# A hybrid attention block on one core: projection pieces of the next unit dealt to the steps by twos

## The chip, the cores and the metric

The kernel runs on one core of one Trainium2 chip. The metric is the device time of one execution in microseconds (us), as the median of several runs; less is better. Five engines work side by side, each on its own list of instructions and in the order of that list, tied together by semaphores: TensorE (PE, matmuls and transposes; PEld its weight loads), VectorE (DVE), ScalarE (ACT), GpSimd (POOL) and SyncE (SP, which here only issues DMAs).

## The reference

One layer of a streaming encoder on 1024 frames of width 1024, all in float32:

```
h = RMSNorm(x)
a_q, a_k, a_v, b_q, b_k, b_v, c_q, c_k, c_v, c_f, gates = split(h @ w_in)
o_a = differential attention   (4 heads, two score maps each, values 128 wide)
o_b = chunked band attention   (8 heads, own chunk and 8 chunks before it)
o_c = forgetting attention     (8 heads, causal, cumulative log-forget bias)
x = x + (sum over branches of sigmoid(gate) * (o @ w_br)) @ w_out
x = x + SwiGLU(RMSNorm(x));   out = RMSNorm(x)
```

Every attention is: scores = q k^T plus a bias, softmax over the keys, then times v.

## The kernel before

The program has four blocks one after the other: norm, attention, merge of the branches, feed-forward. Only the attention block is touched (76 to 764 us of the span). float32 products are made of three float32r matmuls of a high and a low part: `three_passes` (L193 to L197) issues hi*hi (L195), hi*lo (L196) and lo*hi (L197), each 128x128 by 128x512.

**Units and steps.** The attention has 12 units, four per branch: units 0 to 3 are branch A, 4 to 7 branch B, 8 to 11 branch C. A unit is one pair of score maps (a pair of heads in B and C, the two maps of one head in A), and it runs in 16 steps, each one block of 128 queries of one of the two maps (`place_of`, L72). Later steps have more keys: 1 to 8 tiles of 128 keys in A and C, at most 5 in B. TensorE's list for one unit is:

```python
for s in range(STEPS + 1):
    if s + 2 < STEPS:
        score(b, c, s + 2, last)
    if s in turns:
        turn_probs(b, c, s)
    next_pieces(pieces_at[s])
    if s >= 2 and s % 2 == 0:
        if b == 0:
            times_v_a(c, s // 2 - 1)
        else:
            times_v_bc(b, c, s // 2 - 1)
```

So step s opens with the scores for step s+2 (L1103, L1104, in C a mask matmul L1106). Then come the transposes of step s's probabilities (L1132; in A only in odd steps, because there two maps are mixed first), then some pieces of projection, and in even steps the product with the values (L1148 and L1150 in A, L1166 and L1167 in B and C).

**What a step's transposes wait for.** The scores of step s+2 are read by VectorE (`read_scores`, L950), which adds the bias and takes the row maximum; ScalarE makes the exponential and the row sum (L812). VectorE takes the reciprocal (L981, in A L992) and the rows are scaled: in B and C the odd steps on VectorE (L984), the even steps on ScalarE (L819); in A VectorE mixes the two maps (`mix_maps`, L997). Only then can TensorE transpose them. The transposes go through two PSUM banks; ScalarE copies each chunk out as the high part (L830 in A, L832 in B and C), VectorE subtracts for the low part (L968, L971).

In its step s VectorE's list is: read the scores of step s+2; make ready the rows of step s+1 (in A, in even steps, mix the maps of steps s and s+1); the low part of step s's transposes; the output of an earlier group (L1008, L1018). ScalarE's list is: the evacuation of a projection group if one is due; output copies; the high part of step s's transposes; in odd steps of B and C the scaling for step s+1; the exponential of step s+2. So the rows of step s+1 are made ready behind the read of the scores of step s+2.

**Pieces.** While a unit runs, TensorE also projects the next unit's k, q and v. That is three slabs of weights by two halves of the frames: six groups, each four pieces, each piece six matmuls of 512 columns (two of the eight k-tiles, three passes). Four of the 24 pieces come before step 0; `PIECES_AT` (L119) says how many go to each step 0 to 16, one list per branch. The last unit has a list of its own. Groups are accumulated in PSUM banks `PROJ_BANKS` = (3, 6, 1, 6, 6, 6); the first piece of a group waits until the bank's previous group is out:

```python
if part == 0 and not (isinstance(unit, int) and unit == 0):
    same = [x for x in range(g) if PROJ_BANKS[x] == PROJ_BANKS[g]]
    pe.wait_ge(proj_out, 6 * unit + (same[-1] + 1 if same else 0))
```

The evacuation (ScalarE L789 to L793 and VectorE L912 to L921, for v ScalarE's L787 alone) stands in those two engines' lists at the steps that `EVAC_AT` (L124) names, before their other work of that step on ScalarE, and in B and C also on VectorE. The split of the next weights is at the steps of `SPLIT_AT` (L129).

Of the kernel before, what the change touches and what calls it, by code (L numbers as in the profile page):

```python
# [103 lines left out]
def halves_of(n):  # L104
# [12 lines left out]
PIECES_BEFORE_V = 2  # L117

PIECES_AT = [  # L119
# [3 lines left out]
]  # L123
EVAC_AT = [  # L124
# [2286 lines left out]
```

## Time and profile before

| | |
|---|---|
| median of 3 runs | 1960.1 us (1957.95 to 1961.31) |
| profiled execution | 1959.0 us, its span 1956.7 us |
| TensorE busy | 1885.1 us, 96% of the span, 9286 matmuls |
| TensorE weight loads | 1580.9 us, 81% |
| VectorE busy | 1136.1 us, 58% |
| ScalarE busy | 815.3 us, 42% |
| DMA | 133.24 MB, mean 68 GB/s |

The profile shows one execution. The device time of that execution is 2.3 us above its span. A matmul of 512 columns is listed with about 0.39 us, but the next one starts 0.23 us later: they overlap, so in the rows below the distance between two starts is the cost, not the listed duration. In a row of the timeline the columns are: start in us from the span's start, listed duration in us, engine, line, operation, output and inputs, shape, count; then in brackets the idle time of the engine before it and what ended it.

### The profile page before, as it was taken

To read this page: it belongs to the slowest core of one execution; us is meant where nothing else is said; L and a number is where in the kernel's file an instruction comes from. 1 tells how busy PE (TensorE), PEld (TensorE's weight loads), DVE (VectorE), ACT (ScalarE), POOL (GpSimd) and SP (SyncE) were. 2 spreads that over 40 slices of the span, in tenths; PEclk is the share of its full clock that TensorE was granted. 3 is DMA by queue.
4 is the path that set the end of the run, shared out by engine and by line. 5 is a ranking of instruction groups with operands and counts; after the bars stand their busy time and mean duration, and the time that the engine had idled before them with its cause. 6 is when DMAs were issued, how large, how long until landed. Compare 5 with 4: busy or idle time off the path is not lost. (4 is left out here: it accounts for less than half of the span.)

```text
span 1956.7 us, 27365 instructions
## 1 busy us (share of the span) xinstructions
PE 1885.1 (96%) x9286; PEld 1580.9 (81%) x9286; DVE 1136.1 (58%) x2161; ACT 815.3 (42%) x1519; POOL 259.8 (13%) x285
## 2 busy tenths in 40 slices
PE   5999999999999998999999999999999999999996
PEld 3888888888888887888888878777888888888885
DVE  5466666656676676224332247787566655666556
ACT  5455656666776676223331122433222322223223
POOL 2311111111111100000000000033111221112213
PEclk9999999999999999999999999999999999999998
DMA  7423222221323212113112131102211212112112
GB/s 239 127 69 83 57 78 68 79 72 49 86 55 87 70 44 92 54 48 92 43 37 81 48 120 57 44 22 66 63 43 43 64 46 61 43 43 64 49 37 97
DMA packets 145232, 133.24 MB, mean 68 GB/s; under 512 B 7316, under 2 KB 130324, under 8 KB 142856
## 3 DMA queue, kind: packets, MB, share of 16 engines
q1 hardware_dynamic: 142936, 131.77, 22.7%
q10 hardware_dynamic: 2224, 0.56, 0.1%
q8 instruction: 38, 0.62, 0.1%
q14 instruction: 34, 0.28, 0.0%
HBM read 109.17 MB, written 16.06 MB: 64 GB/s over the span
## 5 line engine op out<-in xcount | busy, mean ns | idle before, releaser
L195 PE MATMUL ps<-h_hi,w_hi 128*128 128x512 f32 x1104 | 447.1, 405 | 10.0 <-DVE w_lo L1405 4.7
L197 PE MATMUL ps<-h_hi,w_lo 128*128 128x512 f32 x1104 | 432.9, 392 | 0.0
L196 PE MATMUL ps<-h_lo,w_hi 128*128 128x512 f32 x1104 | 432.8, 392 | 0.0
L195 PEld LDWEIGHTS ps<-h_hi,w_hi 128*128 128x128 f32 x1104 | 209.1, 189 | 52.0 <-DVE w_lo L1405 4.8
L197 PEld LDWEIGHTS ps<-h_hi,w_lo 128*128 128x128 f32 x1104 | 208.5, 189 | 45.9
L196 PEld LDWEIGHTS ps<-h_lo,w_hi 128*128 128x128 f32 x1104 | 209.2, 189 | 38.0
L1992 DVE TENSOR_TENSOR residual<-residual,ps 128x512 f32<-128x512 f32 x240 | 161.8, 686 | 113.0 <-PE ps L197 104.8
L751 POOL TENSOR_TENSOR w_lo<-w_raw,w_hi 128x256 fp32r<-128x256 f32 x138 | 102.2, 772 | 549.6 <-ACT w_hi L778 514.5
L1893 ACT ACTIVATE w_hi<-bias 128x512 fp32r<-128x512 f32 x60 | 37.8, 630 | 294.4 <-POOL bias L1769 239.3
L1769 POOL TENSOR_TENSOR bias<-w_raw 128x512 f32<-128x512 f32 x20 | 25.8, 1289 | 997.7 <-DVE act_lo L2006 577.2
L195 PE MATMUL ps<-w_down_hi,act_hi 128*128 128x512 f32 x352 | 139.0, 395 | 13.4 <-DVE act_lo L2144 7.5
L197 PE MATMUL ps<-w_down_hi,act_lo 128*128 128x512 f32 x352 | 137.6, 391 | 0.0
L196 PE MATMUL ps<-w_down_lo,act_hi 128*128 128x512 f32 x352 | 137.5, 391 | 0.0
L950 DVE CUSTOM_DVE_ANT_0 probs_bc<-ps,bias 128x640 f32<-128x640 f32 (+7 forms) x128 | 90.5, 707 | 66.2 <-PE ps L1104 28.2
L832 ACT ACTIVATE probs_tb_hi<-ps 128x384 fp32r<-128x384 f32 (+2 forms) x192 | 81.9, 461 | 51.8 <-PE ps L1132 50.0
L971 DVE TENSOR_TENSOR probs_tb_lo<-ps,probs_tb_hi 128x384 fp32r<-128x384 f32 (+2 forms) x192 | 93.5, 515 | 15.8 <-ACT probs_tb_hi L832 14.8
L1103 PE MATMUL ps<-k_stack,q_stack 128*128 128x320 f32 (+5 forms) x288 | 97.6, 343 | 0.6 <-DMA k_stack<-k_stack 0.6
L1373 ACT ACTIVATE gate_sigmoid<-ps 128x512 f32<-128x512 f32 x46 | 27.4, 598 | 165.6 <-PE ps L197 165.5
L1104 PE MATMUL ps<-k_stack,q_stack 128*128 128x320 f32 (+5 forms) x288 | 95.1, 334 | 0.0
L195 PE MATMUL ps<-h_hi,w_lo 128*128 128x512 f32 x240 | 93.4, 389 | 0.0
L196 PE MATMUL ps<-h_lo,w_lo 128*128 128x512 f32 x240 | 93.4, 389 | 0.0
L195 PEld LDWEIGHTS ps<-w_down_hi,act_hi 128*128 128x128 f32 x352 | 66.2, 188 | 33.1 <-issue 12.8
(286 smaller groups left out, 3837.7 us busy)
## 6 DMA issues: line engine op xcount, KB each, us to landing
w_raw<-in_w_in SPq DMA_DIRECT2D x60, 512.0 KB, 3.8
w_raw<-in_w_gate_up SPq DMA_DIRECT2D x44, 512.0 KB, 3.8
k_stack<-k_stack SPq DMA_DIRECT2D x24, 512.0 KB, 6.0
w_down_raw<-in_w_down SPq DMA_DIRECT2D x11, 1024.0 KB, 4.9
x_all<-in_x SPq DMA_DIRECT2D x8, 512.0 KB, 8.2
bias<-bias_a_scratch SPq DMA_DIRECT2D x4, 1024.0 KB, 5.8
heads_bc_scratch<-heads_out SPq DMA_DIRECT2D x8, 512.0 KB, 2.9
bias<-neg_c_scratch SPq DMA_DIRECT2D x4, 1024.0 KB, 5.2
```

What stands on the lines that cost most here:

```text
L195: nc.tensor.matmul(out, w_hi, x_hi, start=first, stop=False)
L196: nc.tensor.matmul(out, w_hi, x_lo, start=False, stop=False)
L197: return nc.tensor.matmul(out, w_lo, x_hi, start=False, stop=last)
L751: last = nc.gpsimd.tensor_tensor(w_lo[part], w_raw[part], w_hi[part].bitcast(F32), ALU.subtract)
L832: nc.scalar.activation(turned_place(ptb_hi, b, i, m, tile, size), turn_bank[lc % 2][:, 0:size * P].rearrange("p (t q) -> p t q", q=P), ACT ...
L950: nc.vector.tensor_tensor_reduce(out=row_view(probs_of(b, s)[:, 0:n * P], n), in0=scores_view(s, n), in1=row_view(window, n), scale=-1.0, ...
L971: nc.vector.tensor_tensor(turned_place(ptb_lo, b, i, m, tile, size), turn_bank[lc % 2][:, 0:size * P].rearrange("p (t q) -> p t q", q=P), ...
L1103: nc.tensor.matmul(dst, q, k_st[:, par, 2 * m, keys], start=True, stop=False)
L1104: last_one = nc.tensor.matmul(dst, q, k_st[:, par, 2 * m + 1, keys], start=False, stop=not diagonal)
L1373: nc.scalar.activation(sig[:, half, :], src, ACT.Sigmoid).then_inc(sig_done, 1)
L1893: nc.scalar.activation(c_hi[n], raw[n], ACT.Copy).then_inc(high, 1)
L1992: nc.vector.tensor_tensor(res[:, t, cols], res[:, t, cols], src, ALU.add).then_inc(added, 1)
```

## The change

`PIECES_AT` gets other numbers. Each list still adds up to 20 and nothing else in the program differs: the same instructions, the same waits, the same steps of evacuation and split. Every step now has two pieces, that is a run of twelve projection matmuls, or none.

```diff
 PIECES_AT = [
-    [2, 2, 2, 2, 1, 1, 1, 1, 0, 0, 2, 1, 1, 1, 1, 2, 0],
-    [3, 2, 1, 1, 1, 2, 0, 1, 1, 2, 0, 1, 1, 2, 0, 2, 0],
-    [2, 1, 2, 2, 1, 2, 2, 1, 1, 1, 0, 1, 0, 2, 0, 2, 0],
+    [2, 2, 2, 2, 2, 0, 2, 0, 0, 0, 2, 2, 0, 2, 0, 2, 0],
+    [2, 2, 2, 2, 0, 2, 0, 2, 0, 2, 0, 2, 0, 2, 0, 2, 0],
+    [2, 2, 2, 2, 0, 2, 2, 0, 2, 0, 0, 2, 0, 2, 0, 2, 0],
 ]
```

The lists stand for A, B and C, for steps 0 to 16. They are used by units 0 to 10 (four units of A, four of B, three of C).

## Rows read from the trace of the kernel before

**Rows 1.** The page: busy time of each engine.

```profile
PE 1885.1 (96%) x9286; PEld 1580.9 (81%) x9286; DVE 1136.1 (58%) x2161; ACT 815.3 (42%) x1519; POOL 259.8 (13%) x285
```

**Rows 2.** Waits of TensorE, 76 to 765: total us, times, longest.

```profile
PE ps L1132 <- ACT probs_bc L819: 4.8, 3, 3.3
PE ps L1132 <- DVE probs_a L997: 4.1, 4, 1.2
...
```

**Rows 3.** Windows: length, busy time per engine, PEclk = granted clock, DMA.

```profile
76.00:302.00 226.00, 221.38 (x1232) 191.88 (x1233) 144.99 (x343) 129.63 (x270) 37.95 (x54) 1.00 0.27 73
...
714.00:764.00 50.00, 43.36 (x275) 38.81 (x274) 37.62 (x107) 34.88 (x78) 1.44 (x2) 0.93 0.09 32
```

**Rows 4.** Timeline of TensorE in unit 2, branch A, steps 7 to 13.

```profile
216.75 0.60 PE L1132 MATMUL ps<-ident_r,probs_a 128*128 128x128 f32 x4
...
218.58 0.34 PE L1103 MATMUL ps<-k_stack,q_stack 128*128 128x384 f32 x1
...
221.99 0.77 PE L1132 MATMUL ps<-ident_r,probs_a 128*128 128x128 f32 x5 [0.90 <-DVE probs_a L997]
222.51 0.45 PE L1103 MATMUL ps<-k_stack,q_stack 128*128 128x448 f32 x1
...
227.48 0.37 PE L1103 MATMUL ps<-k_stack,q_stack 128*128 128x448 f32 x1
...
235.00 0.93 PE L1132 MATMUL ps<-ident_r,probs_a 128*128 128x128 f32 x7
```

**Rows 5.** Timeline of VectorE in the same unit, steps 7 to 12.

```profile
218.63 0.34 DVE L1008 SCALAR_TENSOR_TENSOR heads_out<-ps,rinv,o_low 128x128 f32<-128x128 f32 x1
219.66 0.96 DVE L950 CUSTOM_DVE_ANT_0 probs_a<-ps,bias 128x768 f32<-128x768 f32 x1 [0.69 <-PE ps L1104]
...
221.05 0.89 DVE L997 SCALAR_TENSOR_TENSOR probs_a<-probs_a,ratio 128x640 f32<-128x640 f32 x1
...
233.31 1.15 DVE L997 SCALAR_TENSOR_TENSOR probs_a<-probs_a,ratio 128x896 f32<-128x896 f32 x1
```

**Rows 6.** Timeline of TensorE in unit 4, branch B, steps 5 to 10.

```profile
323.99 0.60 PE L1132 MATMUL ps<-ident_r,probs_bc 128*128 128x128 f32 x4
...
335.60 0.71 PE L1132 MATMUL ps<-ident_r,probs_bc 128*128 128x128 f32 x5
336.34 0.50 PE L195 MATMUL ps<-h_hi,w_hi 128*128 128x512 f32 x1
...
339.19 0.30 PE L1103 MATMUL ps<-k_stack,q_stack 128*128 128x320 f32 x1
```

**Rows 7.** Timeline of VectorE in unit 4, steps 4 to 9.

```profile
322.37 0.66 DVE L984 TENSOR_SCALAR probs_bc<-probs_bc,rinv 128x512 f32<-128x512 f32 x1
...
335.59 0.69 DVE L921 SCALAR_TENSOR_TENSOR q_stack<-ps,q_stack 64x512 fp32r<-64x512 f32 x1
```

**Rows 8.** Timeline of ScalarE in unit 4, step 9.

```profile
334.27 0.59 ACT L792 ACTIVATE q_stack<-ps 64x512 fp32r<-64x512 f32 x1
```

**Rows 9.** Timeline of TensorE in unit 9, branch C, steps 5 to 10.

```profile
613.66 0.60 PE L1132 MATMUL ps<-ident_r,probs_bc 128*128 128x128 f32 x4
...
622.94 0.47 PE L195 MATMUL ps<-h_hi,w_hi 128*128 128x512 f32 x1
...
624.41 0.30 PE L1103 MATMUL ps<-k_stack,q_stack 128*128 128x320 f32 x1
...
625.09 0.77 PE L1132 MATMUL ps<-ident_r,probs_bc 128*128 128x128 f32 x5
...
631.70 0.71 PE L1132 MATMUL ps<-ident_r,probs_bc 128*128 128x128 f32 x5
```

**Rows 10.** Timeline of VectorE in unit 9, step 4.

```profile
612.14 0.87 DVE L984 TENSOR_SCALAR probs_bc<-probs_bc,rinv 128x512 f32<-128x512 f32 x1
```

**Rows 11.** Timeline of ScalarE in unit 9, steps 7 and 9.

```profile
624.21 0.83 ACT L819 ACTIVATE probs_bc<-probs_bc,rinv 128x640 f32<-128x640 f32 x1 [0.69 <-DVE rinv L981]
...
630.36 0.83 ACT L819 ACTIVATE probs_bc<-probs_bc,rinv 128x640 f32<-128x640 f32 x1 [0.18 <-DVE rinv L981]
```

## The prediction

> **What bounds the kernel now.** I read the page's busy times first: TensorE is busy in 96% of the span, VectorE in 58%, ScalarE in 42% [rows 1]. Then the waits of TensorE in the attention block, the only part touched: the largest are 4.8 us for rows that ScalarE scales (3.3 of it one wait, in the last unit, whose list of pieces is not changed) and 4.1 us in four waits for VectorE's mix, one per unit of A [rows 2]. So there is little idle time to win, and the block's time is TensorE's work as long as the other engines have each step's rows ready. The timelines are read last, for how close they come to not being ready: the end of the releasing instruction against the start of the transposes. These starts repeat from unit to unit of a branch (four units of A, four of B, the three of C with changed pieces), so one unit stands for each.
>
> **The price of a piece.** A run of six behind transposes takes 624.41 - 622.94 = 1.47 us [rows 9], a run of twelve 339.19 - 336.34 = 2.85 [rows 6]. The second six cost 1.38, the first 0.09 more. That 0.09 belongs to whatever follows transposes: scores of 448 columns are listed with 0.45 behind transposes and 0.37 elsewhere [rows 4]. A run that leaves a step hands its 0.09 to the scores or the value product. I count the joining of runs at nothing; if the 0.09 went with the run, see the first rival.
>
> **What moves.** The work is the same, and so are all evacuation and split steps. Only the sums of pieces at each step differ, by one at most. Where the new list is one ahead, TensorE does everything 1.38 later there, where it is one behind, up to 1.47 earlier, unless a wait stops it. What matters is an even-numbered step that loses its piece while the odd step before it gains one. The scores that open the even step come 1.38 later; VectorE reads them before it makes ready the next step's rows (its list is in order); yet TensorE, with its sum of pieces level again, comes to those rows no later than before. The slack there is eaten by 1.38. From the end of the rows to the transposes that wait for them it takes 0.05 (a mix ends at 221.05 + 0.89 = 221.94, its transposes start at 221.99) [rows 4, 5].
>
> **Branch A, step 13** (step 11 has 2 for 1, step 12 none for 1). The mix before it ended at 233.31 + 1.15 = 234.46, the transposes began at 235.00 [rows 4, 5]. The scores of step 14 open step 12, hence the mix ends at 235.84 and the transposes start at 235.89: 0.89 later, times 4 is 3.6 us.
>
> **Branch A, steps 7 to 9** (6: 2 for 1; 7: none for 1; 8: none as before). The transposes of step 7 (216.75) come 1.38 later, the scores of step 10 (218.58) at the same time as before, as the piece between them is gone [rows 4]. VectorE's output instruction behind step 7's low part ends at 218.63 + 0.34 + 1.38 = 220.35 instead of 218.97. The read of scores 10, which had been waiting for TensorE (0.69) and began at 219.66, now waits for VectorE itself: 0.69 later, and so the mix and the transposes at 221.99 [rows 4, 5]. The value product of step 8 waits too, for step 7's low part, but inside that time. One unit of the four reads these scores about half as late; I take 0.6 on average: 2.4 us. That adds to the wait that is there already.
>
> **Branch B, step 5** (3: 2 for 1; 4: none for 1). The scaled rows were ready at 322.37 + 0.66 = 323.03 [rows 7], used at 323.99 [rows 6]. With 1.38 they are ready at 324.41, used at 324.46: 0.47 times 4 is 1.9 us.
>
> **Branch B, step 9** (7: 2 for 1; 8: none for 1). The transposes have slack, but the first piece of step 9 opens group 4 in bank 6 and waits until group 3 is out. VectorE ended that at 335.59 + 0.69 = 336.28 and the piece started at 336.34 [rows 6, 7], already some 0.3 behind the transposes of 335.60 that take about 0.46. Group 3 is complete a step earlier in the new list, but its evacuation stands in step 9 of ScalarE's and VectorE's lists, behind the exponential and low part of step 8's work; ScalarE began it at 334.27 with no idle time before it [rows 8]. All that work hangs on scores and transposes that open step 8, 1.38 later. So the evacuation ends at 337.66 and the twelve matmuls start 1.38 later: 5.5 us. Queued behind that piece are all later TensorE instructions.
>
> **Branch C, step 5** (3: 2 as before, sum one ahead; 4: none for 1). Rows ready at 612.14 + 0.87 = 613.01 [rows 10], used at 613.66 [rows 9]; now 614.39 and 614.44: 0.78 times 3 is 2.3 us.
>
> **Branch C, steps 7 to 11** (7: none for 1; 8: 2 for 1; 9: none for 1; 11: 2 for 1). Here it is the odd step that loses. The rows of step 8 are scaled by ScalarE until 624.21 + 0.83 = 625.04, after it sat 0.69 for VectorE's reciprocal [rows 11]; the transposes start at 625.09 [rows 9]. Nothing in that chain comes earlier when the six matmuls of 622.94 go, so their 1.47 turns into a wait, and the piece they carried is paid again in step 8: 1.38. From there the scores of step 11 and all behind them are 1.38 later; the scaling for step 10, which ended at 630.36 + 0.83 = 631.19 [rows 11], ends at 632.57, and step 10's transposes start at 632.62 instead of 631.70 [rows 9], though step 9's piece is gone. That is 0.92 late with one piece still owed, which step 11 pays with 1.38. VectorE then serves low parts and scaled rows of steps 9 to 11 close behind each other, by my estimate 0.2 more. Steps 7 to 11 cost 0.92 + 0.2 + 1.38 = 2.5 in all (this holds step 8's 1.38), times 3 is 7.5 us.
>
> **The sum.** A 6.0, B 7.4, C 9.8: 23.2 us. The profiled execution took 1959.0 (span 1956.7 and 2.3 around it), so 1982.2; that execution lies 1.1 under the median of 1960.1. Bounds: if every chain had room, nothing is added. If each piece that is moved on became a whole wait where I have named one (two places in A, two in B, three in C), that is (8 + 8 + 9) x 1.38 = 34.5, or 1993.5.
>
> **The clock.** The four units of A ran at a granted clock of 1.00 with waits of up to 1.2 in them [rows 2, 3]; in the last unit, which holds the wait of 3.3, the mean fell to 0.93 [rows 2, 3], a share of it spent at 1.2 instead of 2.4 GHz. The longest new wait, at step 8 of C, is about 1.47 and 0.2 that was there: 1.7. I take a clock that stays. [...]
>
> **Rivals.** First, the other side: the waits don't come, because pieces are only filler and the chains have room wherever they stand; then what is left is the 0.09 per run behind transposes. Such runs go down by 2 in each unit of A, 3 in B and C: 8 + 12 + 9 = 29, times 0.09 is 2.6 us less: 1956.4, no slower. It decides if VectorE's and ScalarE's work isn't tied to the late scores. Against it: the slacks above are 0.05 to 0.96 and one piece is 1.38. Chance 0.05.
>
> Second, the evacuation in B is not late: with group 3 done a step earlier, ScalarE could have it out before. Then 5.5 go and the 0.3 wait there too, four times: 1982.2 - 5.5 - 1.2 = 1975.5. For it: the group's last matmul comes 1.5 us or more earlier. Against it: the order of the lists, and no idle time at 334.27 [rows 8]. Chance 0.13.
>
> Third, the clock drops at the waits of step 8 in C. The last unit lost 0.07 of 50 us, 3.5 us [rows 3]; three times that is 10.5: 1992.7. Chance 0.08.
>
> **The numbers.** Forecast 0.74, rivals 0.05, 0.13, 0.08. The forecast's own range is about a quarter of the sum to each side, 1976 to 1988; the second rival is taken in, the first and part of the third left out: 1973 to 1990. A measurement tells about 0.2% (4 us) from no change. Slower by more: 0.94, the forecast and the last two with a little taken off for slips; within 0.2%: 0.04, faster 0.02, both out of the first.
>
> **What would show it.** In the changed trace the transposes of step 13 in A wait about 0.9 for VectorE's mix, those of step 9 about 1.6 with what was there; the first piece of step 9 in B waits over 1 us for VectorE's L921; the transposes of step 8 in C wait about 1.7 for ScalarE's L819, those of step 10 about 0.9. TensorE's waits in the attention rise by some 20 us, its matmul starts within a run stay 0.23 apart, and nothing behind the attention changes in length. It is wrong if unit lengths of B grow by less than 1 us, or if a run of twelve starts sooner than its 2.85 allows.

## The result and the profile after

The changed kernel takes 1979.62 us (median of 4 runs, 1977.53 to 1981.42), the kernel before 1959.03 (4 runs): a ratio of 1.0111, 95% interval 1.0091 to 1.0132. It is slower by about 20.6 us; forecast were 1982.2 in a range of 1973 to 1990. The profiled execution of the changed kernel took 1980.25 us, its span 1978.4.

The page's busy times of the changed kernel, against [rows 1]:

```profile
PE 1889.2 (95%) x9286; PEld 1580.0 (80%) x9286; DVE 1135.1 (57%) x2161; ACT 815.3 (41%) x1519; POOL 259.9 (13%) x285
```

The same instructions, and the same work within about 4 us on every engine. What is new is waiting. The waits of TensorE in the attention block, 76 to 790 (columns: total us, times, longest), against [rows 2]:

```profile
PE ps L1132 <- ACT probs_bc L819: 9.4, 6, 3.3
PE ps L1148 <- DVE heads_out L1008: 4.1, 4, 1.0
PE ps L195 <- DVE q_stack L921: 3.9, 4, 1.0
PE ps L1132 <- DVE probs_a L997: 3.6, 8, 0.7
PE ps L1132 <- DVE probs_tb_lo L971: 3.1, 8, 0.8
PE ps L1132 <- DVE probs_bc L984: 2.7, 8, 0.6
...
```

The new ones come in fours and threes and sums of these, one for each unit of a branch (L971 and L984 hold one wait of 0.2 more each, in the last unit). Lengths of the units, from one unit's first score matmul to the next's, say where: all of the loss is in the attention.

| units | before, us each | changed, us each | more, sum |
|---|---|---|---|
| A, 0 to 3 | 56.41, 56.53, 56.23, 56.39 | 58.24, 57.75, 57.64, 57.71 | 5.8 |
| B, 4 to 7 | 56.55, 56.58, 57.76, 56.59 | 58.13, 58.23, 59.30, 58.23 | 6.4 |
| C, 8 to 10 | 61.48, 61.53, 61.52 | 64.84, 64.91, 64.86 | 10.1 |

Together 22.3 us; the spans differ by 21.7. Of A's 5.8, 0.38 stands in unit 0 before its step 1, where the lists are the same; two experiments below that begin A with the changed kernel's list (the named places undone, steps 6 and 7 undone) don't have it, so it isn't the change's. The forecast had 6.0, 7.4 and 9.8. Now the places. In unit 2 of A, TensorE's rows that answer to [rows 4]:

```profile
223.91 0.38 PE L1148 MATMUL ps<-v_split,probs_ta_hi 128*128 128x256 f32 x1 [1.03 <-DVE heads_out L1008]
...
226.01 0.77 PE L1132 MATMUL ps<-ident_r,probs_a 128*128 128x128 f32 x5 [0.19 <-DVE probs_a L997]
...
239.81 0.98 PE L1132 MATMUL ps<-ident_r,probs_a 128*128 128x128 f32 x7 [0.72 <-DVE probs_a L997]
```

and VectorE's, that answer to [rows 5]:

```profile
223.44 0.34 DVE L1008 SCALAR_TENSOR_TENSOR heads_out<-ps,rinv,o_low 128x128 f32<-128x128 f32 x1
223.69 0.95 DVE L950 CUSTOM_DVE_ANT_0 probs_a<-ps,bias 128x768 f32<-128x768 f32 x1
...
225.07 0.89 DVE L997 SCALAR_TENSOR_TENSOR probs_a<-probs_a,ratio 128x640 f32<-128x640 f32 x1
...
238.61 1.15 DVE L997 SCALAR_TENSOR_TENSOR probs_a<-probs_a,ratio 128x896 f32<-128x896 f32 x1
```

The read of scores 10 has no idle time before it any more (it had 0.69 in [rows 5]): it follows the output instruction. The 0.90 that the transposes of step 9 waited before has become 1.03 at the value product of step 8 and 0.19 at the transposes. At step 13 a mix that used to be ready 0.54 ahead ends at 239.76, 0.05 before its transposes.

In unit 4 of B, TensorE's rows that answer to [rows 6]:

```profile
330.48 0.66 PE L1132 MATMUL ps<-ident_r,probs_bc 128*128 128x128 f32 x4 [0.18 <-DVE probs_bc L984]
...
342.40 0.77 PE L1132 MATMUL ps<-ident_r,probs_bc 128*128 128x128 f32 x5 [0.17 <-DVE probs_tb_lo L971]
344.16 0.51 PE L195 MATMUL ps<-h_hi,w_hi 128*128 128x512 f32 x1 [0.98 <-DVE q_stack L921]
...
347.01 0.30 PE L1103 MATMUL ps<-k_stack,q_stack 128*128 128x320 f32 x1
```

and VectorE's evacuation, against [rows 7]:

```profile
343.41 0.69 DVE L921 SCALAR_TENSOR_TENSOR q_stack<-ps,q_stack 64x512 fp32r<-64x512 f32 x1
```

The piece at 344.16 waits until that is out (343.41 + 0.69 = 344.10), and behind it twelve matmuls take 347.01 - 344.16 = 2.85, exactly as before. In unit 9 of C, against [rows 9] and [rows 11], TensorE, then ScalarE, then VectorE's low part of step 9:

```profile
630.36 0.66 PE L1132 MATMUL ps<-ident_r,probs_bc 128*128 128x128 f32 x4 [0.60 <-DVE probs_bc L984]
...
641.88 0.76 PE L1132 MATMUL ps<-ident_r,probs_bc 128*128 128x128 f32 x5 [1.56 <-ACT probs_bc L819]
...
649.38 0.77 PE L1132 MATMUL ps<-ident_r,probs_bc 128*128 128x128 f32 x5 [0.78 <-DVE probs_tb_lo L971]
```

```profile
641.00 0.83 ACT L819 ACTIVATE probs_bc<-probs_bc,rinv 128x640 f32<-128x640 f32 x1 [0.69 <-DVE rinv L981]
...
648.50 0.83 ACT L819 ACTIVATE probs_bc<-probs_bc,rinv 128x640 f32<-128x640 f32 x1 [0.18 <-DVE rinv L981]
```

```profile
648.38 1.00 DVE L971 TENSOR_TENSOR probs_tb_lo<-ps,probs_tb_hi 128x384 fp32r<-128x384 f32 x2
```

ScalarE's two scalings wait 0.69 and 0.18 for VectorE's reciprocal, the same as before: nothing in that chain became quicker when a piece went out of the way. Step 10's transposes (649.38) wait 0.78 and not the 0.9 forecast, and the profile puts that to the low part, which ends at 649.38; the scaling that I had named ends at 649.33. Two bounds meet there. Last the granted clock over C (columns as in [rows 3]):

```profile
543.00:740.00 197.00, 186.83 (x1116) 163.86 (x1115) 133.19 (x349) 127.19 (x266) 26.09 (x36) 1.00 0.23 66
```

It stayed at 1.00 with three waits of about 1.56 in it.

### The profile page after: what moved, and what is told of

It reads as the page before. It is cut to its first block and busy times, and to the rows that moved or that the text cites. A ratio compares the mean times of both kernels' runs of the same rounds, so it can differ in the third digit from the quotient of the medians.

```text
span 1978.4 us, 27365 instructions
## 1 busy us (share of the span) xinstructions
PE 1889.2 (95%) x9286; PEld 1580.0 (80%) x9286; DVE 1135.1 (57%) x2161; ACT 815.3 (41%) x1519; POOL 259.9 (13%) x285
## 5 line engine op out<-in xcount | busy, mean ns | idle before, releaser
L751 POOL TENSOR_TENSOR w_lo<-w_raw,w_hi 128x256 fp32r<-128x256 f32 x138 | 102.3, 773 | 571.8 <-ACT w_hi L778 535.0
L971 DVE TENSOR_TENSOR probs_tb_lo<-ps,probs_tb_hi 128x384 fp32r<-128x384 f32 (+2 forms) x192 | 93.5, 515 | 16.4 <-ACT probs_tb_hi L832 15.6
L1132 PE MATMUL ps<-ident_r,probs_bc 128*128 128x128 f32 x528 | 81.1, 277 | 15.4 <-ACT probs_bc L819 9.4
```

What stands on the lines that cost most here:

```text
L751: last = nc.gpsimd.tensor_tensor(w_lo[part], w_raw[part], w_hi[part].bitcast(F32), ALU.subtract)
L971: nc.vector.tensor_tensor(turned_place(ptb_lo, b, i, m, tile, size), turn_bank[lc % 2][:, 0:size * P].rearrange("p (t q) -> p t q", q=P), ...
L1132: last = nc.tensor.transpose(turn_bank[lc % 2][:, x * P:(x + 1) * P], src[:, tile * P:(tile + 1) * P], ident[:, :])
```

## The experiments

Each was timed against the kernel before. The times tell one or two tenths of a percent; the unit lengths of the profiled executions repeat to 0.1 to 0.3 us from unit to unit of a branch (unit 0 and unit 6 excepted, which have something of their own at their start), so they carry the finer readings.

**The named places undone.**

```diff
-    [2, 2, 2, 2, 2, 0, 2, 0, 0, 0, 2, 2, 0, 2, 0, 2, 0],
-    [2, 2, 2, 2, 0, 2, 0, 2, 0, 2, 0, 2, 0, 2, 0, 2, 0],
-    [2, 2, 2, 2, 0, 2, 2, 0, 2, 0, 0, 2, 0, 2, 0, 2, 0],
+    [2, 2, 2, 2, 2, 0, 2, 0, 0, 0, 2, 1, 1, 2, 0, 2, 0],
+    [2, 2, 2, 2, 0, 2, 0, 1, 1, 2, 0, 2, 0, 2, 0, 2, 0],
+    [2, 2, 2, 2, 0, 2, 2, 1, 1, 1, 0, 1, 0, 2, 0, 2, 0],
```

> The changed lists with three places undone: in A steps 11 and 12 back to 1, 1; in B steps 7 and 8 back to 1, 1; in C steps 7, 8, 9 and 11 back to 1, 1, 1 and 1. All other steps stay in twos. Theory (the loss sits at single places, where an engine's ordered list hangs on scores that come a piece later): only A's step 9, B's step 5 and C's step 5 stay late, so units of A are 0.6 longer than before (4 of them), of B 0.3 (4), of C 0.8 (3): 2.4 + 1.2 + 2.4 = 6 us over the kernel before, some 16 under the changed one. Rival (dealing by twos costs by itself, evenly: 22.3 us for the 41 pieces that change their step, 0.54 each): 14 of the 41 are put back, so 27 x 0.54 = 14.7 us over the kernel before.

Measured: 1.0033 of the kernel before (1.0021 to 1.0045), 6.5 us. Units of A are 0.4 longer than before in the mean, of B 0.3 (unit 6 not longer at all), of C 0.83: 5.1 us. The waits:

```profile
...
PE ps L1148 <- DVE heads_out L1008: 4.1, 4, 1.0
PE ps L1132 <- DVE probs_bc L984: 3.0, 9, 0.6
...
PE ps L1132 <- DVE probs_a L997: 0.8, 4, 0.2
...
```

The wait for L921 is gone, and L997 keeps only the 0.2 of step 9. With two thirds of the moved pieces still moved, under a third of the loss is left. An even cost of dealing by twos falls.

**Only the named places.** The complement: the lists of before with these places alone as in the changed kernel.

```diff
-    [2, 2, 2, 2, 1, 1, 1, 1, 0, 0, 2, 1, 1, 1, 1, 2, 0],
-    [3, 2, 1, 1, 1, 2, 0, 1, 1, 2, 0, 1, 1, 2, 0, 2, 0],
-    [2, 1, 2, 2, 1, 2, 2, 1, 1, 1, 0, 1, 0, 2, 0, 2, 0],
+    [2, 2, 2, 2, 1, 1, 1, 1, 0, 0, 2, 2, 0, 1, 1, 2, 0],
+    [3, 2, 1, 1, 1, 2, 0, 2, 0, 2, 0, 1, 1, 2, 0, 2, 0],
+    [2, 1, 2, 2, 1, 2, 2, 0, 2, 0, 0, 2, 0, 2, 0, 2, 0],
```

> The lists of before with only these three places changed: A steps 11, 12 to 2, 0; B steps 7, 8 to 2, 0; C steps 7, 8, 9, 11 to 0, 2, 0, 2. Theory: A's units 0.9 longer than before, B's 1.3, C's 2.6, that is 3.6 + 5.2 + 7.8 = 16.6 us over the kernel before. Rival (evenly by moved pieces): 14 x 0.54 = 7.6 us.

Measured: 1.0081 (1.0067 to 1.0095), 15.9 us. The units are longer by 1.0 in A, 1.3 in B, 2.6 in C, in sum 4.0 + 5.0 + 7.7 = 16.7. With the 5.1 of the experiment before that makes 21.8 of 22.3: the places add up, and no cost of another kind is left that these readings could tell.

**The mix ahead of the read, changed lists.** The two instructions' places in VectorE's list are exchanged, in A alone:

```diff
-                    if s + 2 < STEPS:
-                        read_scores(b, c, s + 2)
                     if b == 0 and s % 2 == 0 and s < STEPS:
                         mix_maps(c, s // 2)
+                    if s + 2 < STEPS:
+                        read_scores(b, c, s + 2)
```

> The changed lists, and in branch A VectorE mixes the maps of a step before it reads the scores of two steps on (two lines of its list exchanged). Theory (the transposes of A wait because the mix stands behind the read of late scores): the wait of 0.7 for the mix at step 13 goes in all four units and that of step 9 too, units of A are 0.9 to 1.5 shorter than in the changed kernel, 3.6 to 6 us in all; B and C are unchanged. The scores read later could delay the evacuation behind them at step 10, which is why the lower end is 3.6. Rival (the mix waits for ScalarE's exponentials, whatever VectorE's order): no change in A, and within 1 us of the changed kernel.

Measured: 1.0105 (1.0090 to 1.0121). Units of A 57.40, 57.25, 57.25, 57.25, in sum 2.2 us less than in the changed kernel; B and C as there. The waits of TensorE:

```profile
...
PE ps L195 <- DVE q_stack L921: 5.2, 8, 1.0
...
PE ps L1148 <- DVE heads_out L1008: 4.1, 4, 1.0
...
```

No wait for L997 is left, so the cause at step 13 is shown: the mix did not wait for the exponentials but stood behind the read. The expected 3.6 to 6 fell short because at step 9 another bound was behind: the value product of step 8 still waits 1.0 for L1008, and with the read later, L921's evacuation is later too and step 10's first piece waits for it (eight waits now for L921, four of them in A).

**The mix ahead of the read, lists of before.** The same exchange.

> The lists of before with the same exchange in A. Theory: the wait for the mix at step 9 (4.1 us in four units) goes; as the read of the scores and the evacuation behind it then come later, the first piece of step 10 may wait about 0.5, so units of A are 0.5 to 1.2 shorter than before: 2 to 5 us under the kernel before, and so under both kernels. Rival (the mix waits for ScalarE's exponentials): within 1 us of the kernel before.

Measured: 1954.2 against 1957.38, a ratio of 0.9985 (0.9976 to 0.9994): faster than both kernels, by 2.9 us. Units of A 56.28, 55.75, 55.74, 55.74. The waits that are left in the attention:

```profile
...
PE ps L1132 <- ACT probs_bc L819: 4.5, 3, 3.3
PE ps L1166 <- DVE heads_out L1018: 1.9, 1, 1.9
PE ps L195 <- DVE q_stack L921: 1.0, 4, 0.2
PE ps L1132 <- DVE probs_bc L984: 0.2, 1, 0.2
```

The 4.1 us for L997 of [rows 2] are gone, 1.0 of them come back at the evacuation. The units of A are shorter by 2.0 in sum and not by 3.1: some 0.2 a unit comes back at the transposes of step 13 and the run behind them (in unit 2 0.90 from their start to the run's, before 0.68), a place with no row in this list, and 0.4 is unit 0's start again.

**B's evacuation a step earlier, changed lists.**

```diff
-    {1: 0, 2: 1, 5: 2, 9: 3, 13: 4, 16: 5},
+    {1: 0, 2: 1, 5: 2, 8: 3, 13: 4, 16: 5},
```

> The changed lists, and in branch B the evacuation of group 3 stands in step 8 of ScalarE's and VectorE's lists instead of step 9. Group 3 is complete by then. Theory (the wait of 1.0 of step 9's first piece comes from the place of the evacuation in the lists): that wait goes in all four units. But VectorE's two instructions of 0.69 now stand ahead of its read of the scores of step 10, so the rows of step 9 come about 1.2 later and the transposes of step 9 wait that much more: units of B stay within 0.5 of the changed kernel's 58.2. Rival (the piece waits because the group is finished late): the wait stays and nothing else moves.

Measured: 1.0127 (1.0111 to 1.0144), an interval that overlaps the changed kernel's; units of B 58.19, 58.20, 59.45, 58.23, as in the changed kernel. The waits of TensorE have no row for L921 any more; instead:

```profile
...
PE ps L1132 <- DVE probs_tb_lo L971: 8.3, 8, 1.5
...
```

In the changed kernel that row had 3.1. The piece no longer waits and the transposes of step 9 wait 1.45 in unit 4. The evacuation's place in the list did hold the piece, and giving it a better place costs as much on VectorE: step 8 has no room for both.

**Rows ahead of the read in B and C too, changed lists.** A has the exchange of before; shown are the lines for B and C.

```diff
+                    ready_first = s in {1: (4, 8), 2: (4, 7, 9)}.get(b, ())
+                    if ready_first:
+                        scale_probs(b, c, s + 1)
                     if s + 2 < STEPS:
                         read_scores(b, c, s + 2)
-                    if b > 0 and s + 1 < STEPS:
+                    if b > 0 and s + 1 < STEPS and not ready_first:
                         scale_probs(b, c, s + 1)
```

> The changed lists; in A VectorE mixes before it reads the next scores, as before; and in B at steps 4 and 8, in C at steps 4, 7 and 9 it makes the next step's rows ready before it reads the scores of two steps on. Theory (rows wait behind the read of late scores): the wait at step 5 goes in B (0.3 a unit) and C (0.75 a unit); in C the rows of step 8 are scaled some 0.6 earlier and those of step 10 some 0.15, while B's first piece of step 9 still waits, now for ScalarE's exponential. Units of B 57.9 instead of 58.2, of C 63.4 instead of 64.9, A as with the mix first: 7.6 us under the changed kernel in all. Rival (ScalarE's chain sets these rows): B and C unchanged.

Measured: 1.0092 (1.0075 to 1.0109). Units of B 58.01, 58.04, 58.92, 58.05, of C 63.92, 63.99, 63.98, of A as with the mix first: 1.8 + 0.9 + 2.7 = 5.4 us less than changed, not 7.6. The waits (this kernel's L921 has kept its line, its L1132 is L1135):

```profile
PE ps L1135 <- ACT probs_bc L819: 9.4, 13, 3.3
PE ps L195 <- DVE q_stack L921: 6.7, 8, 1.4
...
PE ps L1135 <- DVE probs_bc L984: 0.3, 1, 0.3
...
```

The waits of step 5 for L984 are gone (2.7 to 0.3), and in unit 9 the wait at step 8 falls from 1.56 to 0.76: both theory. What fell short is C's 1.5, of which 0.9 came: 0.78 is won at the transposes of step 5 and 0.80 at those of step 8, but 0.33 and 0.36 of it are lost again by the transposes one step later. B's piece waits 1.35 instead of 0.98, and gives back most of its gain there.

**Twos where no loss is named.**

```diff
-    [2, 2, 2, 2, 1, 1, 1, 1, 0, 0, 2, 1, 1, 1, 1, 2, 0],
-    [3, 2, 1, 1, 1, 2, 0, 1, 1, 2, 0, 1, 1, 2, 0, 2, 0],
+    [2, 2, 2, 2, 2, 0, 1, 1, 0, 0, 2, 1, 1, 2, 0, 2, 0],
+    [2, 2, 2, 1, 1, 2, 0, 1, 1, 2, 0, 2, 0, 2, 0, 2, 0],
```

> The lists of before with twos only where the theory names no loss: A steps 4, 5 to 2, 0 and 13, 14 to 2, 0; B steps 0, 2 to 2, 2 and 11, 12 to 2, 0. Theory: units of A and B as before within 0.15, the time within 1 us of the kernel before. Rival (each moved piece costs 0.54): 16 moved, 8.6 us slower. Other rival (a run behind transposes saved is 0.09): 1 us faster.

Measured: 1.0010 (1.0000 to 1.0019), 2 us. Units of B 56.50, 56.53, 57.45, 56.55: 0.04 or 0.05 shorter than before (unit 6 by 0.3); C unchanged; A 0.3 longer (0.6 in the first unit), where at most 0.15 was expected. So 8.6 is far off, and runs of twelve cost nothing by themselves. A's 0.3 I had not named: with step 5's transposes a piece later, the low part, the output and the read behind them are late, the mix for step 7 with them, and the transposes of step 7 wait 0.07 and start 0.22 later.

**The changed lists, the mix first, steps 6 and 7 undone.** The exchange in VectorE's list is that of the mix ahead of the read; the lists differ by one line:

```diff
-    [2, 2, 2, 2, 2, 0, 2, 0, 0, 0, 2, 2, 0, 2, 0, 2, 0],
+    [2, 2, 2, 2, 2, 0, 1, 1, 0, 0, 2, 2, 0, 2, 0, 2, 0],
```

> The changed lists with the mix first in A, and A's steps 6 and 7 back to 1, 1. With the mix first alone, units of A still took 57.25, and the first value product that waits is that of step 8, 1.0 for VectorE's output instruction behind the low part of step 7's late transposes. Theory: that wait goes and with it what is behind it; units of A come to 55.9, within 0.3 of those with the lists of before and the mix first (55.75). B and C as in the changed kernel. Rival (dealing by twos costs in A whatever the place): 0.4 less a unit at most.

Measured: 1.0097 (1.0080 to 1.0114), units of A 56.83, 56.67, 56.63, 56.63: 0.6 less than with the mix first alone, where 1.35 was expected and the rival allowed 0.4. The wait for L1008 is halved, not gone:

```profile
...
PE ps L1148 <- DVE heads_out L1008: 2.0, 4, 0.5
...
```

In unit 2 the exponential of step 8 starts 27.64 after the unit's start on ScalarE; with the lists of before and the mix first it was 26.28. Its list then has the high part of step 7, and VectorE's low part and L1008 follow. The piece that step 4 still has in place of step 5 fits that delay, as in the experiment before: of the 0.9 by which units 1 to 3 are still longer than with the lists of before and the mix first, 0.7 is there at step 9's transposes, and ahead of them the two lists differ only at steps 4 and 5. No run here undoes both moves in the changed list.

## Why the prediction was right, and where its sizes were off

How late TensorE is at a mark is the mark's start, counted from its unit's first scores, less the same in the kernel before, less 1.38 for each piece that the new list is ahead. The step's share is the growth of that figure across it, as a mean over the branch's units (read at the transposes: in A from step 7 to 9 and from 9 to 13, in B from 4 to 5 and from 8 to 10, in C from 4 to 5 and from 7 to 11):

| place | forecast, us a unit | measured |
|---|---|---|
| A, steps 7 to 9 | 0.6 | 0.47 |
| A, step 13 | 0.89 | 0.89 |
| B, step 5 | 0.47 | 0.30 |
| B, step 9 | 1.38 | 1.32 |
| C, step 5 | 0.78 | 0.76 |
| C, steps 7 to 11 | 2.5 | 2.57 |

**The bound** was right: the loss is waiting of TensorE at the marks that the slacks named, in a kernel whose work did not change.

**The rule** (an even step that loses its piece to the odd step before it) was right in A at step 13, where the exchange in VectorE's list took the wait away, and in B and C at step 5, where making rows ready first did.

**A, steps 7 to 9** came out a fifth smaller (0.59, 0.23, 0.59 and 0.47 in the four units), and the place was not quite mine: the wait stands at the value product, and what it waits for is the output instruction L1008, which follows the low part of step 7 that I named. I took it to lie inside the wait for the mix. It does, but it is a bound of its own: with the mix out of the way it still holds 1.0.

**B, step 5** was the term that was mis-sized, by 0.17 of 0.47. I took the duration of VectorE's scaling from its row, 0.66 [rows 7]. In the changed kernel the same instruction took 0.48:

```profile
329.93 0.48 DVE L984 TENSOR_SCALAR probs_bc<-probs_bc,rinv 128x512 f32<-128x512 f32 x1
```

The means over branch B of that shape, from the grouped view by form, before and then changed (columns: busy us, mean ns, idle time before):

```profile
L984 DVE TENSOR_SCALAR probs_bc<-probs_bc,rinv 128x512 f32<-128x512 f32 x8 | 4.6, 569 | 0.3
```

```profile
L984 DVE TENSOR_SCALAR probs_bc<-probs_bc,rinv 128x512 f32<-128x512 f32 x8 | 3.9, 486 | 0.3
```

The last section says what it lies beside.

**B, step 9** was right with its reason, the order of the lists: the second rival, the group's early end, does not come, and the early evacuation moves the wait without making it less.

**C, steps 7 to 11** was right. From step 7's transposes to step 10's 0.89 is lost with a piece still owed, where I had 0.92, and 0.29 more by step 11's, where I had the estimate of 0.2. The reason I gave fits: VectorE's low part of step 10 then stands behind the scaled rows of step 11 (in unit 9 it starts at 651.93, behind the scaling of 651.39). At step 10 the low part of step 9 holds the transposes as well as the scaling.

**Joining runs at nothing** was nearly right: in the harmless twos a unit of B loses one run behind transposes and is 0.04 or 0.05 shorter, half of the 0.09 that the first rival gives a run. Steps 4 and 5 in A, which I also left at nothing, cost 0.2 a unit in the harmless twos; in the changed kernel nothing of it is left at step 7's transposes, which come 1.38 later there. **The clock** stayed, so the third rival falls.

The sum was 23.2, the units show 22.3 and the medians 20.6, with an interval of about 18 to 26 from the ratio. The difference between 22.3 and 20.6 lies within what the runs of one kernel differ by.

## What to carry to other kernels

Work that fills gaps is not free to move when the total is kept: find, for each instruction that must not wait, how long before it its operands were ready, and move a filler only where that slack exceeds the filler's length. On an engine with an ordered list, put what another engine waits for next ahead of what is needed later; here two lines exchanged gave 2.9 us, where moving the filler lost 20.6. When one wait is taken away, look for the bound just behind it: here a mix hid an output, and an evacuation hid a row's low part.

## What the runs showed of the hardware

VectorE's scaling of 128x512 (L984, SBUF to SBUF) took 486 to 489 ns in nine of its sixteen executions in the kernel before, and 624 to 871 in the seven that lay beside GpSimd's weight split (L751); in the changed kernel 485 to 489 in thirteen and 845 to 855 in three. The split's times in unit 4, before and then changed:

```profile
319.91 2.83 POOL L751 TENSOR_TENSOR w_lo<-w_raw,w_hi 128x256 fp32r<-128x256 f32 x4 [7.03 <-ACT w_hi L778]
```

```profile
326.10 2.83 POOL L751 TENSOR_TENSOR w_lo<-w_raw,w_hi 128x256 fp32r<-128x256 f32 x4 [7.02 <-ACT w_hi L778]
```

Before, the scaling at 322.37 [rows 7] began while the split ran until 322.74; changed, the split ends at 328.93 and the scaling starts at 329.93. The Trainium skill (GPSIMD Engine Reference, "1. Specifications") says that the two engines share SBUF interfaces, with contention for some kinds of VectorE instruction; the durations here agree. In the traces of all ten kernels the 113 executions of this scaling that lay clear of the split took 0.48 or 0.49 and the 47 that lay beside it 0.62 to 0.93, though no run here took the split away to show it alone. So a delay can make a neighbour's instruction shorter, and a duration read from one row carries its neighbours with it.
